# First squares of x on ScalarE and their sums on VectorE, in an eight-core decoder step

## The chip, the cores and the metric

The kernel runs on the 8 cores of one Trainium2 chip, one program on all of them, each with its own slice of the data. The metric is the device time of the slowest core, in microseconds (us).

## What is computed

One inference step of a 2-layer hybrid decoder in fp32: a prompt of 512 positions and 8 sample tokens, model width 1024. Each layer adds half of a gated feed-forward block, a mixer (layer 0: stick-breaking attention with a paged cache; layer 1: a causal convolution module), half of a second feed-forward block, and a gated per-layer embedding. What bears on the change is the very first step:

```python
def rmsnorm(x, g):
    xf = x.astype(jnp.float32)
    y = xf * lax.rsqrt(jnp.mean(xf * xf, axis=-1, keepdims=True) + RMS_EPS) * g
    return y.astype(x.dtype)

def swiglu(h, wg, wu, wd):
    return (jax.nn.silu(h @ wg) * (h @ wu)) @ wd

x += 0.5 * swiglu(rmsnorm(x, norm_ffn1[0]), ffn1_wg[0], ffn1_wu[0], ffn1_wd[0])
```

## The kernel before

Every core holds its window of 512 positions transposed, as x: 128 partitions by 8 blocks (KD) of 128 features, 512 columns each. The weights come as units of 128x2048 fp32 (1 MB) over the DMA queue of SyncE (SP), in the order of use, into a ring of four raw places. ScalarE rounds each unit to w_hi (`hi`, L924 to L934), VectorE subtracts to get w_lo (`lo`, L1305 to L1313), and TensorE computes each product in three matmuls, w_hi by h_hi, w_hi by h_lo and w_lo by h_hi (`window_tile`, L526 to L531). x itself, times the gain of the norm, is split in the same way: ScalarE makes h_hi (`normed_hi`, L936 to L938), VectorE h_lo (`normed_lo`, L1315 to L1319). The norm's factor is applied only behind the matmuls, when VectorE reads a gate or an up tile back (L1364, L1366) times r_bc.

A gate/up unit gives two tiles of 24 matmuls each (8 blocks by 3). Window tiles go round over six banks of PSUM, so tile o waits until VectorE has read tile o - 6 (`slot_free`, L533).

Unit 0 is treated apart. Its first half, its second half and x in four quarters of two blocks come first: the unit over SP's queue (L503 to L505), x over ScalarE's (L960). It is split in three pieces (FIRST_PIECES). ScalarE's order is: the first piece of w_hi, h_hi 0 to 7, two more pieces, three small DMAs (mask, page numbers and rows, L975 to L977), the split of unit 1 (L978), the split of unit 2 (L984), then `window_r(0)`. VectorE's is: the first piece of w_lo, h_lo 0 to 7, two more pieces, its share of the squares (L1347 to L1351), w_lo of unit 1 (L1352), two small preparations, w_lo of unit 2 (L1360), and then the first feature tile. SP waits for the second quarter of x (L506) before it issues unit 1, the constants (L514) and unit 2.

The factor r_bc needs the sum of squares of x over all features. GpSimd makes the squares of blocks 0 to 4 and sums them into acc (`squares(0, m)`, L1747 to L1764), VectorE those of blocks 5 to 7 into ur. Behind unit 0 TensorE adds both over the partitions with the constant matrix of ones (`stat(0)`, L552 to L562), each a matmul of fp32 that the records show as two. ScalarE makes r_bc of it with Ln and Exp (`window_r`, L940 to L949). After the first pass GpSimd copies two masks (L1765 to L1768), which VectorE waits for ahead of its first two products (L1370), and computes page indices. The second pass of `squares`, for the norm ahead of the attention, stays on GpSimd.

Of the kernel before, what the change touches and what calls it, by code (L numbers as in the profile page):

```python
# [19 lines left out]
F32 = mybir.dt.float32  # L20
# [3 lines left out]
ACT = mybir.ActivationFunctionType  # L24
ALU = mybir.AluOpType
# [3 lines left out]
P = 128  # L29
D = 1024  # L30
KD = D // P
FF = 2816
KF = FF // P
SEQ = 512
# [25 lines left out]
SPLIT = 3  # L60

FIRST_PIECES = ((0, UNIT // 2), (UNIT // 2, 3 * UNIT // 4), (3 * UNIT // 4, UNIT))
LATE = 5
NORMS = ("norm_ffn1", "norm_mix", "norm_ffn2", "norm_ple")


# [153 lines left out]
OUT_XT = 2 * KF + len(PARTS) * KD  # L220
# [10 lines left out]
def part_out(part):  # L231

    return 2 * FIRST[part] + part * KD
# [6 lines left out]
def build_program():  # L240
# [26 lines left out]
    with ctx:  # L267
# [33 lines left out]
        def stage_memory(start, *specs):  # L301
            with ExitStack() as stack:
                if start:
                    stack.enter_context(nc.sbuf_tensor(f"below_{specs[0][0]}", [P, start // 4], F32))
                return [stack.enter_context(nc.sbuf_tensor(n, s, d)) for n, s, d in specs]

        ROW = SEQ * 4
        R_H, R_A = KD * T * 4, 3 * KD * T * 4
# [4 lines left out]
            ("a_hi", [P, max(PARTS), SEQ], F32R), ("a_lo", [P, max(PARTS), SEQ], F32R), ("r_bc", [P, SEQ], F32), ("sq", [P, 2, SEQ], F32),  # L313
            ("gr", [P, 2, SEQ], F32), ("prod", [P, 2, SEQ], F32), ("acc", [P, SEQ], F32), ("ur", [P, SEQ], F32))

        before, = stage_memory(R_T + 5 * ROW, ("before", [P, P], F32))

        k_t, = stage_memory(0, ("k_t", [P, KD, SEQ], F32))
# [33 lines left out]
        ps = ctx.enter_context(nc.psum_tensor("ps", [P, 8, 512], F32))  # L352
# [10 lines left out]
        split_hi, split_lo, unit_used, out_done = (sem(n) for n in ("split_hi", "split_lo", "unit_used", "out_done"))  # L363
        told = {"unit_used": unit_used, "out_done": out_done}

        (const_ok, mask_ok, bias_ok, index_ok, h_hi_ok, h_lo_ok, sq_ok, acc_ok, late_ok, stat_mm, log_ok, r_ok, evac,
         silu_ok, prod_ok, a_hi_ok, a_lo_ok) = (sem(n) for n in (
            "const_ok", "mask_ok", "bias_ok", "index_ok", "h_hi_ok", "h_lo_ok", "sq_ok", "acc_ok", "late_ok", "stat_mm",
            "log_ok", "r_ok", "evac", "silu_ok", "prod_ok", "a_hi_ok", "a_lo_ok"))

        (tok_stat, tok_log, tok_r, qn_ok, qr_ok, qt_mm, qt_ok, k_sq, k_log, k_r, k_ok, v_mm, v_ok, vs_ok) = (sem(n) for n in (
# [18 lines left out]

        conv_out, k_out, v_out, vs_out, y_out = (sem(n) for n in ("conv_out", "k_out", "v_out", "vs_out", "y_out"))


        def banks_of(o):

# [104 lines left out]
        @block.sync  # L500
        def _(sp):
            half = UNIT // 2
            sp.dma_start(raw(0)[:, 0:half], weights[0][:, 0:half]).then_inc(gates_in, 16)  # L503
            sp.wait_ge(gates_in, 16)
            sp.dma_start(raw(0)[:, half:], weights[0][:, half:]).then_inc(raw_in[0], 16)  # L505
            sp.wait_ge(x_in[1], 16)  # L506
            for u in range(1, UNITS):
                if u == MORE_FROM:
                    sp.wait_ge(unit_used, U_OUT)
                if RAW_BEFORE[u] is not None:  # L510
                    raw_free(sp, RAW_BEFORE[u])
                sp.dma_start(raw(u), weights[u]).then_inc(raw_in[RAW_PLACE[u]], 16)
                if u == 1:
                    sp.dma_start(con[:, :], consts).then_inc(const_in, 16)  # L514
            for b in range(2):
                sp.wait_ge(x_ok, 12 + b + 1)
                sp.dma_start(out_y[:, b * NB:(b + 1) * NB], x_tok[:, b * NB:(b + 1) * NB]).then_inc(y_out, 16)
            sp.wait_ge(y_out, 32)
            sp.wait_ge(k_out, 32)
            sp.wait_ge(v_out, 32)  # L520
            sp.wait_ge(vs_out, 16)
# [3 lines left out]
        def _(pe):  # L525
# [25 lines left out]

            def stat(n):  # L552

                sums = [acc]
                pe.wait_ge(acc_ok, LATE + n * KD)
                if n == 0:
                    pe.wait_ge(const_in, 16)
                    pe.wait_ge(late_ok, 2 * (KD - LATE) - 1)
                    sums.append(ur)
                for part in sums:  # L560
                    ins = pe.matmul(ps[:, 6, :], ones, part[:, :], start=part is acc, stop=part is sums[-1])
                ins.then_inc(stat_mm, 1)  # L562


            piece_starts = [start for start, _ in FIRST_PIECES]
# [355 lines left out]
        def _(act):  # L921
# [50 lines left out]
            first_hi(1)  # L972
            first_hi(2)
            made[0] += 1
            act.dma_start(before[:, :], mask).then_inc(before_in, 16)  # L975
            act.dma_start(page_t[:, :], pages).then_inc(page_in, 16)
            act.dma_start(row_t[:, :], rows).then_inc(page_in, 16)  # L977
            hi()  # L978


            for part, tiles in enumerate(PARTS):
                for f in range(tiles):
                    q, o = FIRST[part] + f, part_out(part) + 2 * f
                    hi()  # L984
                    if q == 0:
                        act.wait_ge(const_ok, 3)
                        window_r(0)
                        act.preload_act_table_set(SILUS)
                    act.wait_ge(evac, o + 1)
                    act.activation(gr[:, q % 2, :], gr[:, q % 2, :], ACT.Silu).then_inc(silu_ok, 1)  # L990
                    act.wait_ge(prod_ok, q + 1)
                    if part and f == 0:
                        wait_out(act, part_out(part) - 1)
                    act.activation(a_hi[:, f, :], prod[:, q % 2, :], ACT.Copy).then_inc(a_hi_ok, 1)  # L994
                o0, units = part_out(part) + 2 * tiles, tiles * KD // 16
                for u in range(units):
                    hi()
                    for m in range(16 * u // tiles, 16 * (u + 1) // tiles):
                        if part == len(PARTS) - 1:
                            act.wait_ge(evac, o0 + m + 1)  # L1000
                            normed_hi(("norm_mix", 0), m)
                            if m % 4 == 3:
                                act.wait_ge(h_hi_ok, KD + m + 1)
                                act.activation(h_hi[:, m - 3:m + 1, SEQ:T], h_hi[:, m - 3:m + 1, 0:NS], ACT.Copy).then_inc(hi_copied, 1)
# [297 lines left out]
        def _(dve):  # L1302
# [41 lines left out]
            first_lo_part(2)  # L1344
            made[0] += 1

            dve.tensor_tensor(ur[:, :], x[:, LATE, 0:SEQ], x[:, LATE, 0:SEQ], ALU.mult).then_inc(late_ok, 1)  # L1347
            for n, m in enumerate(range(LATE + 1, KD)):
                dve.tensor_tensor(gr[:, n % 2, :], x[:, m, 0:SEQ], x[:, m, 0:SEQ], ALU.mult).then_inc(late_ok, 1)
                dve.wait_ge(late_ok, 2 * n + 2)  # L1350
                dve.tensor_tensor(ur[:, :], ur[:, :], gr[:, n % 2, :], ALU.add).then_inc(late_ok, 1)  # L1351
            lo()  # L1352
            dve.tensor_scalar(qg[:, :], vec[:, COL_QG:COL_QG + 1], HD ** -0.5, None, ALU.mult).then_inc(bias_ok, 1)
            dve.tensor_scalar(minus_bias[:, :], vec[:, COL_BIAS:COL_BIAS + NH], -1.0, None, ALU.mult).then_inc(bias_ok, 1)
# [2 lines left out]
            for part, tiles in enumerate(PARTS):  # L1357
                for f in range(tiles):
                    q, o = FIRST[part] + f, part_out(part) + 2 * f
                    lo()  # L1360
                    if q == 0:
                        dve.wait_ge(r_ok, 1)
                    wait_out(dve, o)
                    dve.tensor_tensor(gr[:, q % 2, :], slot(o), r_bc[:, :], ALU.mult).then_inc(evac, 1)  # L1364
                    wait_out(dve, o + 1)
                    dve.tensor_tensor(ur[:, :], slot(o + 1), r_bc[:, :], ALU.mult).then_inc(evac, 1)  # L1366
                    dve.wait_ge(evac, o + 2)
                    dve.wait_ge(silu_ok, q + 1)
                    if q < 2:
                        dve.wait_ge(mask_ok, 2)  # L1370
                    dve.tensor_tensor(prod[:, q % 2, :], gr[:, q % 2, :], ur[:, :], ALU.mult).then_inc(prod_ok, 1)  # L1371
                    dve.wait_ge(a_hi_ok, q + 1)
                    dve.tensor_tensor(a_lo[:, f, :], prod[:, q % 2, :], a_hi[:, f, :].bitcast(F32), ALU.subtract).then_inc(a_lo_ok, 1)
# [368 lines left out]
        def _(pool):  # L1742
# [1 line left out]
            pool.memset(eps[:, 1:2], LN_EPS).then_inc(const_ok, 1)  # L1744
            pool.memset(zero[:, :], 0.0).then_inc(const_ok, 1)

            def squares(n, m):  # L1747
                if n:
                    pool.wait_ge(evac, OUT_XT - KD + m + 1)
                else:  # L1750
                    pool.wait_ge(x_in[m // 2], 16)
                if m == 0:
                    if n:
                        pool.wait_ge(stat_mm, 1)
                    pool.tensor_tensor(acc[:, :], x[:, 0, 0:SEQ], x[:, 0, 0:SEQ], ALU.mult).then_inc(acc_ok, 1)
                    return
                before_it = LATE * n + m
                pool.tensor_tensor(sq[:, m % 2, :], x[:, m, 0:SEQ], x[:, m, 0:SEQ], ALU.mult).then_inc(sq_ok, 1)
                pool.wait_ge(sq_ok, before_it - n)
                pool.wait_ge(acc_ok, before_it)  # L1760
                pool.tensor_tensor(acc[:, :], acc[:, :], sq[:, m % 2, :], ALU.add).then_inc(acc_ok, 1)

            for m in range(LATE):
                squares(0, m)  # L1764
            pool.wait_ge(const_in, 16)  # L1765
            pool.tensor_copy(ident_b[:, :], ident).then_inc(mask_ok, 1)
            pool.wait_ge(before_in, 16)
# [3 lines left out]
            pool.wait_ge(index_ok, 1)  # L1771
            pool.tensor_tensor(index[:, :], index[:, :], row_t[:, :], ALU.add).then_inc(index_ok, 1)
            for m in range(KD):
                squares(1, m)


            pool.wait_ge(index_ok, 2)
# [202 lines left out]
```

## Time and profile before

| | us |
|---|---|
| median of 3 runs | 980.17 (971.64 to 986.94) |
| the profiled execution, its own time | 968.9 |
| its span (first to last instruction, core 4, the slowest) | 967.0 |
| spans of the eight cores | 959.1 to 967.0 |
| TensorE matmuls busy | 912.4 (94%) |
| VectorE, ScalarE, GpSimd busy | 659.4, 485.7, 140.2 |

The profile is that of one execution and of its slowest core. Its span leaves out the 1.9 us of the execution that lie around the instructions. A row such as `9.01 11.76 DVE L1318 ... x8` tells the start in us, how long the merged instructions take, the engine, the line of the kernel and the output and input tiles; in brackets stands for how long the engine was idle before and what ended this. PE is TensorE, DVE VectorE, ACT ScalarE, POOL GpSimd, and SPq or ACTq an engine's queue of DMA issues.

### The profile page before, as it was taken

The page shows a single profiled execution, that of the slowest core. Times are in us where ns is not written, and L with a number is a line of the kernel's source. Part 1 is how long each engine was busy: PE and PEld are TensorE (multiplying, and loading weights), DVE is VectorE, ACT ScalarE, POOL GpSimd, SP SyncE. Part 2 cuts the span into 40 slices and gives each one's busy share as a digit, 9 for nine tenths or more (in the row PEclk, how much of TensorE's full clock was granted, in tenths as well). Part 3 has the DMA queues.
Part 4 walks back from the last instruction along what each step waited for, and adds up shares of the span by engine and source line. Part 5 has one row for each costly group of instructions (what it writes and reads, how often), then busy time and mean ns, then how long its engine had stood idle before and what let it go on. Part 6 is the DMA issues. An engine that isn't in the chain of part 4 may idle for free.

```text
span 967.0 us, 11701 instructions; the slowest of 8 cores (959.1 to 967.0 us)
## 1 busy us (share of the span) xinstructions
PE 912.4 (94%) x4052; PEld 672.9 (70%) x4052; DVE 659.4 (68%) x533; ACT 485.7 (50%) x502; POOL 140.2 (15%) x83
## 2 busy tenths in 40 slices
PE   4999999999999999999889899999999998699997
PEld 2788888888888888666666666766667655466774
DVE  6644433444434456866699478899998878788996
ACT  3422212222212223555646368778777656477775
POOL 5200000000000016145489010000000016000000
PEclk9999999999999999999899699999999999699999
DMA  8533222232222232723435889999999999299993
GB/s 270 188 99 119 87 87 87 93 114 99 87 90 84 98 121 88 237 99 121 148 107 139 206 232 339 343 343 335 339 340 343 338 339 278 38 320 342 343 334 124
DMA packets 31721, 191.93 MB, mean 198 GB/s; under 512 B 5760, under 2 KB 6080, under 8 KB 10032
## 3 DMA queue, kind: packets, MB, share of 16 engines
q1 hardware_dynamic: 24992, 179.06, 54.8%
q0 software_dynamic: 2624, 9.33, 3.8%
q10 hardware_dynamic: 4048, 2.80, 1.1%
q8 instruction: 34, 0.56, 0.2%
q14 instruction: 23, 0.19, 0.1%
HBM read 189.87 MB, written 1.30 MB: 198 GB/s over the span
## 4 chain that ended last, share of the span: by engine, by line
PE 70%; DVE 11%; DMA 8%; issue 4%; ACT 3%; POOL 2%; ACTq 1%; DVEq 0%; POOLq 0%; SPq 0%
PE ps L530 42%; PE ps L603 23%; DVE w_lo L1312 5%; DMA w_raw<-weights 4%; DMA page<-cache_k,index 3%; ACT w_hi L934 2%; PE ps L614 2%; POOL page L1789 2%; DMA x<-xt 1%; DVE y_raw L1675 1%; DVE sg_p L1441 1%; PE ps L710 1%; PE ps L728 1%; PE ps L805 0%; DVE sg_m L1435 0%
## 5 line engine op out<-in xcount | busy, mean ns | idle before, releaser
L1312 DVE TENSOR_TENSOR w_lo<-w_raw,w_hi 128x2048 fp32r<-128x2048 f32 x107 | 244.2, 2291 | 61.2 <-ACT w_hi L934 60.4
L934 ACT ACTIVATE w_hi<-w_raw 128x2048 fp32r<-128x2048 f32 x107 | 204.0, 1911 | 118.5 <-PE ps L530 81.1
L530 PE MATMUL ps<-h_hi,w_hi 128*128 128x512 f32 x480 | 194.7, 406 | 13.5 <-DVE h_lo L1318 12.7
L530 PE MATMUL ps<-h_hi,w_lo 128*128 128x512 f32 x480 | 191.8, 400 | 0.0
L530 PE MATMUL ps<-h_lo,w_hi 128*128 128x512 f32 x480 | 191.6, 399 | 0.0
L1312 DVE TENSOR_TENSOR w_lo<-w_more,w_hi 128x2048 fp32r<-128x2048 f32 x57 | 129.7, 2288 | 16.2 <-ACT w_hi L934 15.4
L603 PE MATMUL ps<-w_hi,n_hi 128*96 128x512 f32 x312 | 124.6, 399 | 9.5 <-DVE n_lo L1550 5.8
L934 ACT ACTIVATE w_hi<-w_more 128x2048 fp32r<-128x2048 f32 x57 | 108.9, 1915 | 29.3 <-PE ps L603 23.0
L603 PE MATMUL ps<-w_hi,n_lo 128*96 128x512 f32 x312 | 123.1, 395 | 0.0
L603 PE MATMUL ps<-w_lo,n_hi 128*96 128x512 f32 x312 | 122.5, 393 | 0.0
L530 PEld LDWEIGHTS ps<-h_hi,w_hi 128*128 128x128 f32 x480 | 91.5, 191 | 39.1 <-issue 18.5
L530 PEld LDWEIGHTS ps<-h_lo,w_hi 128*128 128x128 f32 x480 | 91.7, 191 | 21.3 <-issue 0.7
L530 PEld LDWEIGHTS ps<-h_hi,w_lo 128*128 128x128 f32 x480 | 91.5, 191 | 20.9
L603 PEld LDWEIGHTS ps<-w_hi,n_hi 128*96 128x96 f32 x312 | 50.4, 161 | 35.7 <-issue 16.0
L1366 DVE TENSOR_TENSOR ur<-ps,r_bc 128x512 f32<-128x512 f32 x22 | 15.2, 691 | 83.4 <-PE ps L530 83.4
L530 PE MATMUL ps<-a_hi,w_hi 128*128 128x512 f32 x176 | 68.6, 390 | 0.0
L530 PE MATMUL ps<-a_lo,w_hi 128*128 128x512 f32 x176 | 68.5, 389 | 0.0
L530 PE MATMUL ps<-a_hi,w_lo 128*128 128x512 f32 x176 | 68.5, 389 | 0.0
L994 ACT ACTIVATE a_hi<-prod 128x512 fp32r<-128x512 f32 x22 | 13.9, 632 | 104.4 <-DVE prod L1371 104.4
L603 PEld LDWEIGHTS ps<-w_lo,n_hi 128*96 128x96 f32 x312 | 50.3, 161 | 22.1
L603 PEld LDWEIGHTS ps<-w_hi,n_lo 128*96 128x96 f32 x312 | 50.4, 161 | 19.2
L603 PE MATMUL ps<-w_hi,b_hi 128*96 128x512 f32 x132 | 52.7, 399 | 1.2 <-DVE w_lo L1312 0.9
(212 smaller groups left out, 1139.5 us busy)
## 6 DMA issues: line engine op xcount, KB each, us to landing
w_raw<-weights SPq DMA_DIRECT2D x109, 1024.0 KB, 12.8
w_more<-weights SPq DMA_DIRECT2D x60, 1024.0 KB, 16.6
x<-xt ACTq DMA_DIRECT2D x4, 512.0 KB, 9.3
w_raw<-weights SPq DMA_DIRECT2D x2, 512.0 KB, 7.1
con<-consts SPq DMA_DIRECT2D x1, 384.0 KB, 10.1
out_y<-x_tok SPq DMA_DIRECT2D x2, 192.0 KB, 2.1
out_k<-k_t ACTq DMA_DIRECT2D x1, 256.0 KB, 3.0
s_conv<-state POOLq DMA_DIRECT2D x1, 240.0 KB, 6.9
```

Of the source, the lines that this page charges most:

```text
L530: ins = pe.matmul(slot(o), wt[:, pair_slot(u), w], mv[:, k, 0:SEQ], start=first and n == 0, stop=last and n == 2)
L603: ins = pe.matmul(out, st[:, k, :], wt[:, pair_slot(u), w0:w0 + width], start=first and n == 0, stop=last and n == 2)
L614: ins = pe.matmul(ps[0:A, bank, 0:width], full[:, k, :], raw(u)[:, w0:w0 + width], start=first, stop=last)
L710: ins = pe.matmul(ps[head_rows(h), 7, 0:QN], v_tok[:, c, h * HD:(h + 1) * HD], a_t[:, h % 2, c, :], start=c == 0, stop=c == PG - 1)
L728: ins = pe.matmul(ps[:, banks_of(o), s * KD + m:s * KD + m + 1], value_sums[s][:, m * P:(m + 1) * P], ones[:, 0:1], start=True, stop=True)
L934: act.activation(w_hi[:, n % SPLIT, :], raw(u), ACT.Copy).then_inc(split_hi, 1)
L994: act.activation(a_hi[:, f, :], prod[:, q % 2, :], ACT.Copy).then_inc(a_hi_ok, 1)
L1312: dve.tensor_tensor(w_lo[:, n % SPLIT, :], raw(SPLITS[n]), w_hi[:, n % SPLIT, :].bitcast(F32), ALU.subtract).then_inc(split_lo, 1)
L1366: dve.tensor_tensor(ur[:, :], slot(o + 1), r_bc[:, :], ALU.mult).then_inc(evac, 1)
L1441: dve.tensor_tensor(p, p, sg_m[0:QN, h % 2, 1:SEQ], ALU.mult).then_inc(w_ok, 1)
L1675: dve.tensor_reduce(y_raw[:, k, HALO:QN], taps_g(k), AX.X, ALU.add).then_inc(red_ok, 1)
L1789: pool.tensor_tensor(page[:, g % 2, :], page[:, g % 2, :], q_bc[:, :], ALU.mult).then_inc(kq_ok, 1)
```

## The change

The squares of all eight blocks are made by ScalarE (`squared`), two ahead of the three small DMAs and the split of unit 1, three behind that split, and three behind the split of unit 2. VectorE adds them in pairs (`paired`, seven additions in a tree, the last one into acc): pair 0 ahead of w_lo of unit 1, pair 1 ahead of w_lo of unit 2, the other five behind it. The squares lie in acc, ur, sq, gr and two new rows, sq_more, which share memory with a_hi. GpSimd makes none of the first squares; its second pass stays. `stat(0)` is one matmul over acc. SP waits for the third quarter of x instead of the second before it issues unit 1, and issues the constants behind unit 2 instead of unit 1.

```diff
-LATE = 5
+        sq_more, = stage_memory(R_A, ("sq_more", [P, 2, SEQ], F32))
+        SQUARES = (acc[:, :], ur[:, :], sq[:, 0, :], sq[:, 1, :], gr[:, 0, :], gr[:, 1, :], sq_more[:, 0, :], sq_more[:, 1, :])
+        PAIRS = ((0, 1), (2, 3), (4, 5), (6, 7), (0, 2), (4, 6), (0, 4))
...
-            sp.wait_ge(x_in[1], 16)
+            sp.wait_ge(x_in[2], 16)
...
-                if u == 1:
+                if u == 2:
                     sp.dma_start(con[:, :], consts).then_inc(const_in, 16)
...
-                sums = [acc]
-                pe.wait_ge(acc_ok, LATE + n * KD)
                 if n == 0:
                     pe.wait_ge(const_in, 16)
-                    pe.wait_ge(late_ok, 2 * (KD - LATE) - 1)
-                    sums.append(ur)
-                for part in sums:
-                    ins = pe.matmul(ps[:, 6, :], ones, part[:, :], start=part is acc, stop=part is sums[-1])
-                ins.then_inc(stat_mm, 1)
+                    pe.wait_ge(pairs_ok, KD - 1)
+                else:
+                    pe.wait_ge(acc_ok, KD)
+                pe.matmul(ps[:, 6, :], ones, acc[:, :], start=True, stop=True).then_inc(stat_mm, 1)
...
+            def squared(first, last):
+                for m in range(first, last):
+                    act.activation(SQUARES[m], x[:, m, 0:SEQ], ACT.Square).then_inc(square_ok, 1)
+
+            squared(0, 2)
             act.dma_start(before[:, :], mask).then_inc(before_in, 16)
             act.dma_start(page_t[:, :], pages).then_inc(page_in, 16)
             act.dma_start(row_t[:, :], rows).then_inc(page_in, 16)
             hi()
+            squared(2, 5)
...
                     hi()
                     if q == 0:
+                        squared(5, KD)
                         act.wait_ge(const_ok, 3)
                         window_r(0)
...
-            dve.tensor_tensor(ur[:, :], x[:, LATE, 0:SEQ], x[:, LATE, 0:SEQ], ALU.mult).then_inc(late_ok, 1)
-            for n, m in enumerate(range(LATE + 1, KD)):
-                dve.tensor_tensor(gr[:, n % 2, :], x[:, m, 0:SEQ], x[:, m, 0:SEQ], ALU.mult).then_inc(late_ok, 1)
-                dve.wait_ge(late_ok, 2 * n + 2)
-                dve.tensor_tensor(ur[:, :], ur[:, :], gr[:, n % 2, :], ALU.add).then_inc(late_ok, 1)
+            def paired(n):
+                a, b = PAIRS[n]
+                if n < 4:
+                    dve.wait_ge(square_ok, b + 1)
+                else:
+                    dve.wait_ge(pairs_ok, (2, 4, 6)[n - 4])
+                dve.tensor_tensor(SQUARES[a], SQUARES[a], SQUARES[b], ALU.add).then_inc(pairs_ok, 1)
+
+            paired(0)
             lo()
...
+                    if q == 0:
+                        paired(1)
                     lo()
                     if q == 0:
+                        for n in range(2, len(PAIRS)):
+                            paired(n)
                         dve.wait_ge(r_ok, 1)
...
-            for m in range(LATE):
-                squares(0, m)
             pool.wait_ge(const_in, 16)
             pool.tensor_copy(ident_b[:, :], ident).then_inc(mask_ok, 1)
...
             for m in range(KD):
-                squares(1, m)
+                squares(m)
```

## Rows read from the trace of the kernel before

**Rows 1.** The page's part 4: the chain that ended last, by engine

```profile
PE 70%; DVE 11%; DMA 8%; issue 4%; ACT 3%; POOL 2%; ACTq 1%; DVEq 0%; POOLq 0%; SPq 0%
```

**Rows 2.** The chain of 0 to 80 us: start us, us, what

```profile
22.61 5.80 PE ps L530 x24
28.42 1.72 PE ps L561 x4
```

**Rows 3.** Busy time by stretch: us, then each engine's busy us and instructions, clock, DMA

```profile
30.00:386.00 356.00, 356.00 (x1546) 289.79 (x1545) 157.64 (x154) 95.28 (x89) 18.21 (x15) 1.00 0.28 101
```

**Rows 4.** Timeline of TensorE up to 29.7 us, and one of its waits: total, times, longest

```profile
13.76 0.63 PE L530 MATMUL ps<-h_lo,w_hi 128*128 128x512 f32 x1
14.18 0.62 PE L530 MATMUL ps<-h_hi,w_lo 128*128 128x512 f32 x1
...
14.95 0.40 PE L530 MATMUL ps<-h_lo,w_hi 128*128 128x512 f32 x1
15.19 0.39 PE L530 MATMUL ps<-h_hi,w_lo 128*128 128x512 f32 x1
...
28.25 1.02 PE L561 MATMUL ps<-acc,con 128*128 128x512 f32 x2
29.11 1.02 PE L561 MATMUL ps<-ur,con 128*128 128x512 f32 x2
...
PE ps L530 <- DVE h_lo L1318: 12.7, 5, 10.2
```

**Rows 5.** TensorE's timeline around its longest hole, and the stretches in and behind it

```profile
828.28 1.06 PE L882 MATMUL ps<-con,y_b 128*96 128x128 f32 x4 [7.65 <-ACT y_b L1239]
...
834.81 6.56 PE L614 MATMUL ps<-w_raw,c_f 128*96 128x512 f32 x8 [0.93 <-ACT c_f L1276]
...
822.00:823.00 1.00, 0.00 (x0) 0.00 (x0) 0.90 (x3) 0.00 (x0) 0.00 (x0) 1.00 0.60 21
824.00:825.00 1.00, 0.00 (x0) 0.00 (x0) 1.00 (x1) 0.07 (x1) 0.00 (x0) 0.50 0.75 28
...
841.00:842.00 1.00, 1.00 (x5) 0.57 (x4) 1.00 (x1) 0.00 (x0) 0.00 (x0) 1.00 0.00 0
```

**Rows 6.** Timeline of GpSimd: the last sum of its first pass

```profile
20.43 1.49 POOL L1761 TENSOR_TENSOR acc<-acc,sq 128x512 f32<-128x512 f32 x1 [0.20 <-POOL sq L1758]
```

**Rows 7.** Timeline of VectorE, at the start and in the stage where the window is normed again

```profile
9.01 11.76 DVE L1318 SCALAR_TENSOR_TENSOR h_lo<-x,vec,h_hi 128x512 fp32r<-128x512 f32 x8 [0.54 <-ACT h_hi L938]
...
23.68 0.68 DVE L1349 TENSOR_TENSOR gr<-x 128x512 f32<-128x512 f32 x1
24.47 0.69 DVE L1351 TENSOR_TENSOR ur<-ur,gr 128x512 f32<-128x512 f32 x1
...
26.48 2.28 DVE L1312 TENSOR_TENSOR w_lo<-w_raw,w_hi 128x2048 fp32r<-128x2048 f32 x1
28.68 0.15 DVE L1353 TENSOR_SCALAR qg<-vec 128x1 f32<-128x1 f32 x1
...
368.28 0.80 DVE L1318 SCALAR_TENSOR_TENSOR h_lo<-x,vec,h_hi 128x512 fp32r<-128x512 f32 x1 [0.93 <-ACT h_hi L938]
369.00 0.68 DVE L1382 SCALAR_TENSOR_TENSOR x<-ps,x 128x512 f32<-128x512 f32 x1
```

**Rows 8.** Timeline of ScalarE, from the third quarter of x to the split of unit 2

```profile
10.12 1.33 ACT L938 ACTIVATE h_hi<-x,vec 128x512 fp32r<-128x512 f32 x2 [0.62 <-DMA x<-xt]
13.23 1.34 ACT L938 ACTIVATE h_hi<-x,vec 128x512 fp32r<-128x512 f32 x2 [1.77 <-DMA x<-xt]
16.00 0.72 ACT L938 ACTIVATE h_hi<-x,vec 128x512 fp32r<-128x512 f32 x1 [1.43 <-DMA x<-xt]
...
17.24 1.14 ACT L965 ACTIVATE w_hi<-w_raw 128x512 fp32r<-128x512 f32 x2
...
23.96 1.92 ACT L934 ACTIVATE w_hi<-w_raw 128x2048 fp32r<-128x2048 f32 x1 [2.35 <-DMA w_raw<-weights]
```

**Rows 9.** DMA issues in 10.9 to 12 us: KB, us to landing

```profile
w_raw<-weights SPq DMA_DIRECT2D x1, 1024.0 KB, 12.9
```

**Rows 10.** Busy time in 14.5 to 22.6 us, columns as in rows 3

```profile
14.50:22.60 8.10, 4.80 (x16) 2.45 (x16) 8.10 (x6) 4.36 (x6) 7.69 (x6) 1.00 0.98 347
```

More of the change, by code:

```diff
@@ L364, in build_program @@
         told = {"unit_used": unit_used, "out_done": out_done}
-        (const_ok, mask_ok, bias_ok, index_ok, h_hi_ok, h_lo_ok, sq_ok, acc_ok, late_ok, stat_mm, log_ok, r_ok, evac,
+        (const_ok, mask_ok, bias_ok, index_ok, h_hi_ok, h_lo_ok, sq_ok, acc_ok, square_ok, pairs_ok, stat_mm, log_ok, r_ok, evac,
          silu_ok, prod_ok, a_hi_ok, a_lo_ok) = (sem(n) for n in (
-            "const_ok", "mask_ok", "bias_ok", "index_ok", "h_hi_ok", "h_lo_ok", "sq_ok", "acc_ok", "late_ok", "stat_mm",
+            "const_ok", "mask_ok", "bias_ok", "index_ok", "h_hi_ok", "h_lo_ok", "sq_ok", "acc_ok", "square_ok", "pairs_ok", "stat_mm",
             "log_ok", "r_ok", "evac", "silu_ok", "prod_ok", "a_hi_ok", "a_lo_ok"))
@@ L1745, in _, with squares @@
             pool.memset(zero[:, :], 0.0).then_inc(const_ok, 1)
[L1747 to L1751, printed above, removed]
+            def squares(m):
+                pool.wait_ge(evac, OUT_XT - KD + m + 1)
                 if m == 0:
-                    if n:
-                        pool.wait_ge(stat_mm, 1)
+                    pool.wait_ge(stat_mm, 1)
                     pool.tensor_tensor(acc[:, :], x[:, 0, 0:SEQ], x[:, 0, 0:SEQ], ALU.mult).then_inc(acc_ok, 1)
                     return
-                before_it = LATE * n + m
                 pool.tensor_tensor(sq[:, m % 2, :], x[:, m, 0:SEQ], x[:, m, 0:SEQ], ALU.mult).then_inc(sq_ok, 1)
-                pool.wait_ge(sq_ok, before_it - n)
-                pool.wait_ge(acc_ok, before_it)
+                pool.wait_ge(sq_ok, m)
+                pool.wait_ge(acc_ok, m)
                 pool.tensor_tensor(acc[:, :], acc[:, :], sq[:, m % 2, :], ALU.add).then_inc(acc_ok, 1)
-            for m in range(LATE):
-                squares(0, m)
             pool.wait_ge(const_in, 16)
```

## The prediction

> **What bounds the kernel now.** I read the page's chain first, then the chain of the first 80 us in order of time, because every edit of the diff lies ahead of the first gated feature tile. TensorE carries 70% of the whole chain [rows 1]. Within the first 80 us the chain runs over the load of x, h_lo and the split of unit 0 on VectorE, and from 22.61 on it is nothing but matmuls, of which 1.72 us are the statistics [rows 2]. The stretch from 30 to 386 us shows TensorE busy for all of its 356 us [rows 3]. So a change at the start is worth what it moves the moment from which TensorE runs through, plus what it adds to or takes from the matmuls there. I found no later step with a time of its own that could absorb a shift: each load waits for a split or for a used unit, and the work of the other engines hangs on TensorE's tiles.
>
> **The clock at that moment.** TensorE waits 10.2 us for the first h_lo and then runs matmuls 0.42 us apart (14.18 behind 13.76); from 14.5 us on they are 0.24 us apart (15.19 behind 14.95) [rows 4]. These are the 1.2 and the 2.4 GHz level, though the granted clock reads 1.00 at both. Later the trace has one long hole: TensorE idle for 7.65 us ahead of the matmul at 828.28, with the granted clock at 1.00 in 822 to 823, 0.50 in 824 to 825 and 1.00 again in 841 to 842; dense work had started again at 834.81 [rows 5].
>
> **The change, part by part.**
>
> *GpSimd's squares go.* GpSimd makes five squares and four sums, one behind the other, the last of 1.49 us up to 21.9 [rows 6]. In that stretch the eight h_lo of VectorE take 11.76 us, 1.47 us each [rows 7]. Where GpSimd only touches it, the same h_lo takes 0.80 us with the next instruction 0.72 us behind [rows 7], and a product of x with itself takes 0.68 us at 23.68, when GpSimd stands still [rows 7]. I take 0.72 us from start to start for h_lo and 0.60 for a piece or a sum. The bounds are 0.60 and today's 1.47. The Trainium skill, GPSIMD Engine Reference, Key points, says that GpSimd shares its SBUF interfaces with VectorE and contends with instructions that have two SBUF inputs; this trace agrees (0.80 against 1.47 us), and without such a contention the part would be worth nothing (the last rival).
>
> *Where unit 0 then ends on TensorE.* The last quarter of x arrives at 16.00 us [rows 8]. SP now waits for the third quarter (13.23) instead of the second, whose arrival released unit 1, the constants and unit 2 [rows 8]. So the last quarter has the DMA engines to itself and unit 0; I say 15.2 us (bounds: 16.0 unchanged, 14.7 for the 0.52 MB of it alone at 347 GB/s behind 13.2 [rows 10]). From the first h_hi of that quarter to the end of the last piece of w_hi are 2.38 us (16.00 to 18.38) [rows 8], so ScalarE is free at 17.6. On VectorE the last two h_lo start at 15.95 and 16.7, the pieces of w_lo at 17.45 and 18.05; the first ends at 18.05 + 0.1. TensorE today starts the second tile behind that piece at 22.61 [rows 2]; with the same 0.1 us from one engine to the next it would at 18.25, that is 4.36 us earlier, and would reach the statistics at 28.25 - 4.36 = 23.9 us instead of 28.25 [rows 4].
>
> *One statistics matmul instead of two.* Each costs 0.86 us (28.25 to 29.11) [rows 4]. This takes 0.86 us off TensorE.
>
> *The sum is now the last product of a chain of three engines.* Read in program order: ScalarE makes squares 0 and 1, splits unit 1, squares 2 to 4, splits unit 2, squares 5 to 7. VectorE adds pair 0, subtracts unit 1, adds pair 1, subtracts unit 2, and only then adds pairs 2 to 6, after which TensorE may make the statistics, ahead of unit 1. So the statistics wait for the arrival of unit 2, behind which they stood free until now (acc and ur are done when VectorE goes on to w_lo at 26.48, before TensorE gets there at 28.25 [rows 4, 7]). Unit 2 is split from 23.96 us after a wait of 2.35 us for its load [rows 8]. With the constants' 0.39 MB behind it, at 347 GB/s [rows 10], it is 1.13 us earlier: 22.8. Bounds: ScalarE cannot come to it before 22.0 (squares 0 and 1 from 17.6 at 0.52 us each, as the two pieces of w_hi in 1.14 [rows 8]; the split of unit 1 at 1.8; three squares), and if the 3.1 us by which SP issues later (the wait of ScalarE for the third quarter, 1.77 us, and the two h_hi ahead of it, 1.33 us [rows 8]) are lost in full it is 25.9. Then: split 22.8 to 24.7 (1.92), VectorE's subtraction 24.77, its next instruction 2.20 us later as today (26.48 to 28.68) [rows 7, 8], 26.97. Five sums: four steps of 0.60 with the last one 0.19 more, since it waits for the one before (23.68 to 24.47 is 0.79) [rows 7], start at 29.56, end at 30.25. Squares 5 to 7 end at 26.3 and the squares' 0.62 us hide behind the subtraction. The statistics start at 30.35 (29.55 to 33.45 by the bounds).
>
> *The sum on the path.* At full clock unit 1 would follow at 30.35 + 0.86 = 31.2 us, against 28.25 + 1.72 = 29.97 now: 1.24 us later. TensorE is idle from 23.9 to 30.35, 6.5 us; in the hole of rows 5 the granted clock was down to 0.50 before the next matmul came. So the statistics and the head of unit 1 run at the low level. At the kernel's start it took 4.3 us of matmuls (10.2 to 14.5) until the level rose [rows 4], half of which, 2.15 us, is lost against full speed; bounds 0 and 3.1 (half of 834.81 to 841, rows 5). In all +3.4 us; with the bounds +0.4 to +7.4. By the Trainium skill's rule for this (TensorE: Matmul & The Clock Gate, HAM oscillation), a wait between bursts of matmuls lets the clock fall to half, so that the next burst starts cold. By it the sum is +3.4 us, without it +1.2 (the first rival); this trace agrees, with 0.50 granted at 824 us.
>
> *At no cost.* The constants come at about 24 us, before 30.35, and GpSimd's mask copies after them; VectorE asks for these at its first product, behind the statistics, and the first tile of TensorE that needs a bank back from VectorE is that of unit 3, 96 matmuls or 22 us behind them. The masks' and page numbers' DMAs stand behind two squares, about 1 us. Without this cover a late mask would hold TensorE by as much as it is late. The squares' overlay on a_hi, ur, sq and gr is read before these are written.
>
> **The sum.** Profiled execution: span 967.0 + 3.4 = 970.4, its own time 968.9 + 3.4 = 972.3 us. The median of the three runs stands 11.3 us above that execution, and they spread from 971.6 to 986.9, so on that scale I predict 980.2 + 3.4 = 983.6 us.
>
> **Rivals.**
> - *The clock stays up* through the hole. For it: it stayed up through four waits for h_lo that make 2.5 us together [rows 4], and the trace has the fall only once. Against it: rows 5. +1.2 us, 981.4.
> - *Unit 2 comes late.* SP issues 3.1 us later and nothing is won back; the statistics start at 33.45. For it: today unit 2 takes 12.9 us from issue to landing [rows 9]. Against: the engines are 98% busy in 14.5 to 22.6 us [rows 10], so bytes and not issues set the arrival. +6.5 us, 986.7.
> - *Not slower: the sums are in time.* If the pairs were done before TensorE is through unit 0 (23.9 us), both savings would stand: -4.36 - 0.86 = -5.2 us, 975.0. It decides by the start of the statistics: below 26.95 us the change gains with a low clock, below 29.1 without. For it: GpSimd's chain, which ended at 21.9 us, is gone, and a step costs VectorE 0.60 us instead. Against: the subtraction of unit 2 stands ahead of five sums on VectorE, which puts 29.55 us as the floor.
> - *GpSimd is not what slows h_lo.* Then TensorE reaches the statistics at 28.2 as now, the hole is 2 us, the clock stays: +1.2 us, 981.4. Against: 0.80 and 1.47 us for one instruction [rows 7].
>
> **How the numbers follow.** Forecast 0.62, clock stays 0.13, unit 2 late 0.11, sums in time 0.08, GpSimd not the cause 0.06. All cases lie between -5.2 and +7.4 us, under 1% of the time, and the runs' own spread (15 us) is wider than any of them; so the range is 983.6 with some 8 us on either side, 975 to 991.5, which takes in the gaining case's value at its edge. A measurement of this kernel can tell about 2%, 19.6 us, from no change; no case reaches it: faster 0.01, same 0.97, slower 0.02.
>
> **What would show each step.** In the changed kernel's profile h_lo should take 0.6 to 0.8 us and TensorE's second tile start near 18.3 us; ScalarE's split of unit 2 should start at 22 to 24 us; VectorE should run five sums right behind w_lo of unit 2; TensorE should be idle for 5 to 8 us ahead of one statistics matmul near 30 us, named as waiting for VectorE's sum; and the matmuls after it should be 0.43 us apart for some 4 us. The span's part up to unit 1's last matmul should be 3 to 4 us longer. I am wrong if the statistics start before 27 us, if the matmuls behind them are 0.23 us apart at once, or if a later stage moves by more than these few us.

## The result and the profile after

The changed kernel takes 976.5 us (median of 22 runs, 974.9 to 994.2); the kernel before, measured beside it, 972.7 us (22 runs; the three shown ahead of the prediction are the first of them). The ratio is 1.0047, 95% interval 1.0026 to 1.0068: slower by 4.6 us, and within 2%. In some executions two or more cores show a mean granted clock below 0.97 and the time is 8 us or more longer: the ratios leave the longest of these out and the mean core spans below leave all of them out, and on one of the chips, where cores 0 to 3 had 0.91 to 0.93 in every run (the kernel before took 1000.8 us there), four kernels are read only up to the marker explained below, where the two halves of the chip agree.

The two profiled executions lie further apart than the medians: 968.9 us before, 978.0 after (span 976.4 us, core 7). 968.9 is below each of the 22 runs of the kernel before (the lowest took 969.5), so these 9.1 us are not what the change costs.

The chain of the page, after, and the busy time of 30 to 386 us on its core, 7:

```profile
PE 64%; DMA 13%; DVE 11%; issue 5%; ACT 4%; POOL 1%; ACTq 0%; DVEq 0%; SPq 0%; POOLq 0%
```

```profile
30.00:386.00 356.00, 351.57 (x1517) 285.63 (x1518) 156.44 (x154) 94.38 (x87) 13.33 (x13) 0.99 0.29 101
```

TensorE was busy for all of these 356 us before [rows 3]; now 4.43 us are missing, and the granted clock is 0.99. Both come from the first 40 us. VectorE's timeline there:

```profile
12.57 2.75 DVE L1327 SCALAR_TENSOR_TENSOR h_lo<-x,vec,h_hi 128x512 fp32r<-128x512 f32 x4 [0.78 <-ACT h_hi L939]
...
19.40 1.29 DVE L1347 TENSOR_TENSOR w_lo<-w_raw,w_hi 128x512 fp32r<-128x512 f32 x2
20.77 0.69 DVE L1362 TENSOR_TENSOR acc<-acc,ur 128x512 f32<-128x512 f32 x1
24.18 2.29 DVE L1321 TENSOR_TENSOR w_lo<-w_raw,w_hi 128x2048 fp32r<-128x2048 f32 x1 [2.72 <-ACT w_hi L935]
...
28.61 2.29 DVE L1321 TENSOR_TENSOR w_lo<-w_raw,w_hi 128x2048 fp32r<-128x2048 f32 x1 [1.40 <-ACT w_hi L935]
30.82 0.78 DVE L1362 TENSOR_TENSOR gr<-gr 128x512 f32<-128x512 f32 x1
...
33.60 0.69 DVE L1362 TENSOR_TENSOR acc<-acc,gr 128x512 f32<-128x512 f32 x1
```

Four h_lo take 2.75 us, 0.69 each, where they took 1.47 [rows 7]: GpSimd is gone from beside them. VectorE then stands idle for 2.72 us until unit 1 is split and for 1.40 us until unit 2 is, and only then come the five sums. TensorE and ScalarE, same core:

```profile
34.43 2.05 PE L563 MATMUL ps<-acc,con 128*128 128x512 f32 x2 [7.86 <-DVE acc L1362]
35.49 1.42 PE L534 MATMUL ps<-h_hi,w_hi 128*128 128x512 f32 x1
36.70 0.63 PE L534 MATMUL ps<-h_lo,w_hi 128*128 128x512 f32 x1
37.13 0.60 PE L534 MATMUL ps<-h_hi,w_lo 128*128 128x512 f32 x1
37.56 0.42 PE L534 MATMUL ps<-h_hi,w_hi 128*128 128x512 f32 x1
37.81 0.39 PE L534 MATMUL ps<-h_lo,w_hi 128*128 128x512 f32 x1
```

```profile
26.60 1.91 ACT L935 ACTIVATE w_hi<-w_raw 128x2048 fp32r<-128x2048 f32 x1 [0.96 <-DMA w_raw<-weights]
```

The only other wait of TensorE in the first 40 us on this core is that for the first h_lo:

```profile
PE ps L534 <- DVE h_lo L1327: 13.6, 1, 13.6
```

On five of the eight cores (1, 2, 4, 5 and 7) it is so: VectorE now keeps ahead of TensorE, and unit 0 ends when TensorE is through its own 48 matmuls. Before, TensorE waited for VectorE at seven or eight places on every core.

The statistics are one matmul (two records), 7.86 us after the last product of unit 0, released by the last sum. From their start to that of the second matmul of unit 1 (36.70) it takes 2.27 us, where one statistics matmul and the same step took 1.09 before (29.11 to 30.20); the next two matmuls start 0.43 us behind each other, and from 37.56 on it is 0.23 to 0.25. The stretches of this core give the clock (columns as in rows 3, so the clock is the third number from the right):

```profile
28.00:30.00 2.00, 0.00 (x0) 0.00 (x0) 1.39 (x1) 2.00 (x4) 1.16 (x1) 1.00 1.02 312
30.00:32.00 2.00, 0.00 (x0) 0.00 (x0) 2.00 (x3) 1.35 (x2) 1.75 (x2) 0.69 0.92 292
32.00:34.00 2.00, 0.00 (x0) 0.00 (x0) 1.90 (x4) 0.00 (x0) 0.00 (x0) 0.50 0.97 357
34.00:36.00 2.00, 1.57 (x3) 0.84 (x3) 0.29 (x1) 0.00 (x0) 0.44 (x2) 0.50 1.05 352
```

**A marker for the start.** The last of the 22 products at line 1366 (1383 in the changed kernel), which VectorE makes when the last gate/up unit of the window is through, is read on all eight cores of each profile. Its mean moves by less than half a us between two profiles of one kernel, which the time of a run does not, since the slowest core of one run also carries what the later stages add by chance. Means over the eight cores, in us:

| | before | after |
|---|---|---|
| VectorE's last h_lo of the start ends | 22.5 | 18.8 |
| TensorE's second tile starts | 24.4 | 20.2 |
| TensorE's last matmul of unit 0 ends | 30.2 | 25.9 |
| the statistics start | 30.0 (28.3 to 32.1) | 32.7 (30.3 to 35.0) |
| TensorE idle ahead of them | none | 6.8 (5.4 to 8.7) |
| ScalarE starts to split unit 2 | 24.6 (23.6 to 26.0) | 25.0 (22.6 to 27.3) |
| marker | 353.2 | 356.8 |

Unit 2 has two groups of cores: 22.6 to 23.2 us on four of them, 26.6 to 27.3 on the other four.

### The profile page after: what moved, and what is told of

Its sections match the earlier page's. It is cut to its first block, busy times and chain, and to the rows that moved or that the text cites. A ratio compares the mean times of both kernels' runs of the same rounds, so it can differ in the third digit from the quotient of the medians.

```text
span 976.4 us, 11689 instructions; the slowest of 8 cores (965.5 to 976.4 us)
## 1 busy us (share of the span) xinstructions
PE 911.2 (93%) x4050; PEld 672.3 (69%) x4050; DVE 652.6 (67%) x535; ACT 490.5 (50%) x510; POOL 124.0 (13%) x74
## 4 chain that ended last, share of the span: by engine, by line
PE 64%; DMA 13%; DVE 11%; issue 5%; ACT 4%; POOL 1%; ACTq 0%; DVEq 0%; SPq 0%; POOLq 0%
PE ps L534 41%; PE ps L604 17%; DMA w_raw<-weights 7%; DVE w_lo L1321 5%; DMA page<-cache_k,index 3%; ACT w_hi L935 2%; DMA w_more<-weights 2%; PE ps L615 2%; POOL page L1799 1%; DMA x<-xt 1%; DVE y_raw L1692 1%; DVE sg_p L1458 1%; PE ps L711 1%; PE ps L729 0%; DVE sg_m L1452 0%
## 5 line engine op out<-in xcount | busy, mean ns | idle before, releaser
L1321 DVE TENSOR_TENSOR w_lo<-w_more,w_hi 128x2048 fp32r<-128x2048 f32 x57 | 129.7, 2288 | 18.3 <-ACT w_hi L935 17.6
L1383 DVE TENSOR_TENSOR ur<-ps,r_bc 128x512 f32<-128x512 f32 x22 | 15.2, 691 | 84.7 <-PE ps L534 84.7
L604 PEld LDWEIGHTS ps<-w_hi,n_lo 128*96 128x96 f32 x312 | 50.4, 161 | 18.8
```

The costliest lines, as they stand in the source:

```text
L604: ins = pe.matmul(out, st[:, k, :], wt[:, pair_slot(u), w0:w0 + width], start=first and n == 0, stop=last and n == 2)
L1321: dve.tensor_tensor(w_lo[:, n % SPLIT, :], raw(SPLITS[n]), w_hi[:, n % SPLIT, :].bitcast(F32), ALU.subtract).then_inc(split_lo, 1)
```

## The experiments

"Before" is the kernel before, run beside each on the same chip. The marker of the kernel before is 353.2 and, in a second profile, 352.8. The last column is steadier than the ratio, since it does not take the slowest core alone: the span of a core, averaged over the eight cores and over the runs of a kernel, less the same for the kernel before beside it. Its standard error is 0.3 to 0.4 us. For the first measurement the spans of the kernel before are not on record.

| run | marker | ratio to before (95%) | mean core span, less before's |
|---|---|---|---|
| changed kernel | 356.8 | 1.0047 (1.0026 to 1.0068) | not on record |
| the same, again | 357.2 | 1.0029 (0.9979 to 1.0079) | +3.5 |
| SP's edits undone | 357.1 | 1.0021 (0.9981 to 1.0061) | +4.1 |
| SP waits for the second quarter | 355.8 | 1.0065 (1.004 to 1.009) | +3.8 |
| the same, again | 356.0 | 1.0034 (0.999 to 1.0078) | +3.0 |
| matmuls in the hole | 354.3 | 1.0032 (1.0014 to 1.0051) | +2.2 |
| GpSimd beside | 358.2 | see text | |
| sums ahead of unit 1 | 349.7 | 0.9982 (0.9963 to 1.0001) | -2.3 |
| statistics behind unit 1 | 347.9 | 0.9959 (0.9936 to 0.9981) | -4.4 |
| the same, SP's edits undone | 347.9 | 0.9953 (0.9915 to 0.9991) | -3.9 |
| before with SP's edits | 352.8 | see text | |
| before, statistics behind unit 1 | 353.8 | see text | |

Marker and mean core span agree within some 1 us. Where they differ, in five of the eight rows, the whole execution is 1 us longer than the marker says; what costs this behind the marker is not shown.

### The statistics behind unit 1

```diff
-                    if u == 0:
+                    if u == 1:
                         stat(0)
```

> The changed kernel with one thing moved: TensorE makes the statistics' matmul behind unit 1 instead of ahead of it. Theory (the loss is TensorE waiting for a sum that hangs on the arrival of unit 2): the hole of 5.4 to 8.7 us ahead of the statistics goes, unit 1 starts within 1.5 us of the end of unit 0, the matmuls of unit 1 stay 0.23 us apart, and the earlier end of unit 0 (25.4 to 27 us instead of 28.2 to 32.1) counts: 3 to 6 us under the kernel before, ratio 0.994 to 0.997. Rival (the loss of 4.6 us lies in later stages, where the two profiles also differ by some 4 us behind unit 2): the ratio stays at 1.002 or above although the hole is gone.

964.8 us against 969.9, ratio 0.9959: the hole is gone and with it the loss. TensorE's only wait of the first 60 us on the profile's core 7 is that for the first h_lo, and the clock stays up:

```profile
PE ps L534 <- DVE h_lo L1327: 13.6, 1, 13.6
```

```profile
38.03 1.02 PE L563 MATMUL ps<-acc,con 128*128 128x512 f32 x2
38.48 0.80 PE L534 MATMUL ps<-h_hi,w_hi 128*128 128x512 f32 x1
```

The marker is 347.9, that is 5.3 us below the kernel before. One moved line turns the loss of 3.6 us into a gain of 5.3, so the wait for the sum, with the low clock behind it, cost the change 8.9 us at the marker, and 7.9 over the whole execution (+3.5 to -4.4). The other theory, a loss in later stages, is out as the main cause.

### The statistics behind unit 1 in the kernel before

> The kernel before with TensorE making the two matmuls of the statistics behind unit 1. Theory (the gain of that order in the changed kernel is the gain of the change's other parts, let through): TensorE has no hole there before, so nothing moves; ratio 0.999 to 1.001. Rival (the order itself gains): 0.997 or less.

This is one of the four kernels that are read only up to the marker, with the two others that are marked "see text" and the second profile of before. Marker 353.8: nothing gained, 0.6 to 1.0 us lost against the two profiles of before. TensorE now waits for w_lo of unit 1, which the two statistics matmuls had covered (core 4):

```profile
PE ps L530 <- DVE w_lo L1312: 0.6, 1, 0.6
```

So the order is worth nothing by itself; it lets through what the other parts of the change give.

### Matmuls in the hole

```diff
                 if n == 0:
-                    pe.wait_ge(const_in, 16)
+                    for count, (told_by, value) in ((8, (split_hi, 2)), (5, (pairs_ok, 3)), (8, (const_in, 16))):
+                        for _ in range(count):
+                            pe.matmul(ps[:, 7, :], w_hi[:, 0, 0:P], h_hi[:, 0, 0:SEQ], start=True, stop=True)
+                        pe.wait_ge(told_by, value)
                     pe.wait_ge(pairs_ok, KD - 1)
```

> The changed kernel with 21 matmuls of 128x512 more on TensorE inside the hole, in three groups; what they write to the free PSUM bank is read by nobody. They change no wait. Theory (the low clock behind the hole costs 2 to 3 us of the 4.6): the statistics' matmul takes 0.6 us per record instead of 2.04 for the two, the matmuls of unit 1 are 0.23 us apart from the first on, 1.5 to 3 us less than the changed kernel, ratio to the kernel before 1.002 to 1.003. Rival (the clock costs nothing that lasts): the time stays at 1.0047, or rises by up to 1 us because the groups delay the statistics on the cores with the shorter hole.

Ratio 1.0032, marker 354.3, 2.5 us below the changed kernel (1.3 by the mean core spans, +2.2 against +3.5). From the start of the statistics to the gate and up tiles of unit 1 read back (the second product of the marker's line) it takes 12.35 us on every core here and 14.1 on the mean of the changed kernel: 1.8 us are the clock (2.0 in its second profile). The rest of the 2.5 us is that the statistics started 0.7 us earlier in this profile, at 31.9. The rows of core 5, and the same two of the changed kernel's core 5:

```profile
33.58 1.10 PE L566 MATMUL ps<-acc,con 128*128 128x512 f32 x2 [0.59 <-DVE acc L1365]
34.11 0.80 PE L534 MATMUL ps<-h_hi,w_hi 128*128 128x512 f32 x1
```

```profile
30.98 2.05 PE L563 MATMUL ps<-acc,con 128*128 128x512 f32 x2 [5.35 <-DVE acc L1362]
32.03 1.42 PE L534 MATMUL ps<-h_hi,w_hi 128*128 128x512 f32 x1
```

### All squares and sums ahead of unit 1

```diff
-            squared(0, 2)
+            squared(0, KD)
...
-            squared(2, 5)
...
-                        squared(5, KD)
...
-            paired(0)
+            for n in range(len(PAIRS)):
+                paired(n)
             lo()
...
-                    if q == 0:
-                        paired(1)
                     lo()
                     if q == 0:
-                        for n in range(2, len(PAIRS)):
-                            paired(n)
```

> The changed kernel with all eight squares on ScalarE and all seven sums on VectorE ahead of the split of unit 1. Theory (order on the two engines is what makes the sum late): the sums end at about 24.5 us, before TensorE is through unit 0, no hole ahead of the statistics; in its place the split of unit 1 ends at about 27.5 us, so TensorE waits 0 to 2 us for it, clock kept; 3 to 5 us under the kernel before, ratio 0.995 to 0.997. Rival (anything on ScalarE ahead of unit 1 costs as much as it saves): the hole moves to unit 1, 4 us or more, ratio 1.00 or above.

Marker 349.7: 3.5 us below the kernel before, as the theory had it at its low end; the ratio, 0.9982, is short of the 0.995 to 0.997 expected. The wait for w_lo of unit 1 that I named is there on three cores only (0, 5 and 7, 0.8 to 1.1 us). On the five others the statistics now wait for the constants, which SP issues behind unit 2 (core 4):

```profile
PE ps L563 <- DMA con<-consts: 1.9, 1, 1.9
```

On core 0 the clock fell after two short waits (rows of TensorE, then stretches):

```profile
23.85 0.39 PE L534 MATMUL ps<-h_hi,w_lo 128*128 128x512 f32 x1
24.91 1.10 PE L563 MATMUL ps<-acc,con 128*128 128x512 f32 x2 [0.67 <-DVE acc L1360]
27.11 0.67 PE L534 MATMUL ps<-h_hi,w_hi 128*128 128x512 f32 x1 [1.10 <-DVE w_lo L1319]
27.59 0.63 PE L534 MATMUL ps<-h_lo,w_hi 128*128 128x512 f32 x1
```

```profile
26.00:27.00 1.00, 0.01 (x1) 0.00 (x0) 1.00 (x3) 0.99 (x2) 0.00 (x0) 1.00 0.82 263
27.00:28.00 1.00, 0.89 (x2) 0.74 (x3) 1.00 (x3) 0.91 (x2) 0.00 (x0) 0.60 0.87 321
28.00:30.00 2.00, 2.00 (x6) 1.59 (x5) 2.00 (x3) 1.49 (x2) 0.40 (x2) 0.50 1.09 242
```

Core 7 had the same two waits, and its clock stayed at 1.00, with the matmuls behind them 0.23 us apart:

```profile
25.05 1.10 PE L563 MATMUL ps<-acc,con 128*128 128x512 f32 x2 [0.70 <-DVE acc L1360]
27.25 0.47 PE L534 MATMUL ps<-h_hi,w_hi 128*128 128x512 f32 x1 [1.11 <-DVE w_lo L1319]
27.56 0.39 PE L534 MATMUL ps<-h_lo,w_hi 128*128 128x512 f32 x1
27.79 0.40 PE L534 MATMUL ps<-h_hi,w_lo 128*128 128x512 f32 x1
```

### SP's two edits, one by one and together

```diff
-            sp.wait_ge(x_in[2], 16)
+            sp.wait_ge(x_in[1], 16)
```

> The changed kernel with SP waiting for the second quarter of x again, the constants still behind unit 2. Theory A (the later issue delays unit 2 on the cores where the third quarter lands at 15.4 us): ScalarE splits unit 2 at 22.5 to 24 us on all cores instead of 26.6 to 27.3 on half of them, the statistics start at 30 to 31.5 us everywhere, 2 to 4 us less than the changed kernel, ratio to the kernel before 1.001 to 1.003. Theory B (bytes set the arrival, as the prediction had it): no difference, unit 2 is split at 26 to 27 us on four cores, ratio 1.004 to 1.005.

> The changed kernel with SP waiting for the second quarter of x, once more, because its first ratio (1.0065) lay above the changed kernel's although its profile was 1.0 us shorter up to the last window product. If that profile tells the truth (SP's later issue costs about 1 us on the mean, 2 to 3 on the late cores): a ratio 0.001 to 0.003 below that of the changed kernel of this same call. If the issue does not matter: the two within 0.001 of each other or reversed again.

Both profiles say that theory A holds for the arrival: unit 2 is split at 23.3 and 24.0 us on the mean instead of 25.0, never later than 24.9, the statistics start at 31.0 and 31.7 instead of 32.7, and the marker is 355.8 and 356.0 against 356.8 and 357.2. So at the marker SP's later issue costs 1.1 us, where two profiles of one kernel differ by up to 0.4. The times do not show it: 1.0065 in the first measurement, and 1.0034 beside 1.0029 for the changed kernel in the second, "within 0.001 of each other". A difference of 1 us is below what these intervals can tell, and the mean core spans (+3.8 and +3.0, against +3.5 for the changed kernel) do not decide it either. 1.0065 (6.3 us) is more than the 2.6 us of its marker; by the mean core span of the same seven runs it is 3.8 us, so most of the excess lies in which core was the slowest.

With both edits undone, the constants again behind unit 1 as well:

> The changed kernel with both edits of SP undone: the squares, sums and the single statistics matmul alone. Theory (the order of ScalarE and VectorE makes the loss, unit 2 sizes it): unit 2 is split at 23.5 to 25.5 us as in the kernel before, the statistics start 7.6 us later, 31 to 33 us, on all cores, a hole of 5.5 to 7 us with the low clock behind it, the last window product 2.5 to 4 us later than in the kernel before; ratio 1.003 to 1.005. Rival (the DMA edits make the loss): ratio 0.999 or less.

The marker is 357.1: the constants ahead of unit 2 cost some 1.1 us, just what the earlier issue gave. Unit 2 is split at 25.1 us on the mean. The expectation was right in its hole (6.6 us on the mean); the ratio, 1.0021, lies below the 1.003 to 1.005 expected, within its interval, and unit 2 and the statistics came up to 1 us later than expected on some cores (26.3 and 34.0 us at the latest). The rival, that the edits of SP make the loss, is out.

The edits alone, in the kernel before:

> The kernel before with the two edits of SP alone: unit 1 behind the third quarter of x, the constants behind unit 2. Theory (the squares on ScalarE and VectorE make the loss, the DMA order only sizes it): unit 1 is split in time (24 us or before, while TensorE is busy with unit 0 until 28 to 32), the constants land at 24 to 28 us, within 1 us of when TensorE asks for them; ratio 0.999 to 1.002. Rival (the DMA order alone makes the loss): the constants or unit 1 come later than TensorE's end of unit 0, a hole of over 3 us, ratio 1.003 or more.

Marker 352.8, no change: TensorE asks for the constants at 29.7 us there and for unit 1 behind them, and both have come. The median was 1001.3 us beside 1000.8 for the kernel before.

And both undone in the kernel with the statistics behind unit 1:

> The changed kernel with the statistics behind unit 1 and both edits of SP undone. If the edits of SP help where the sum is out of the way (the last quarter of x has the DMA engines to itself): the last window product 0.5 to 1.5 us later than in the run with the statistics behind unit 1 (347.9 us), ratio to the kernel before 0.996 to 0.998. If they do nothing there, or harm: 347 to 348 us and 0.994 to 0.996.

The marker is 347.9 both with and without them: where nobody waits for the sum, SP's edits do nothing.

### GpSimd beside the changed kernel

```diff
+            rows3 = (page[:, 0, 0:SEQ], page[:, 0, SEQ:2 * SEQ], page[:, 1, 0:SEQ])
+            beside, steps = sem("beside"), 0
+            for m in range(5):
+                pool.wait_ge(x_in[m // 2], 16)
+                pool.tensor_tensor(rows3[m % 2 + 1 if m else 0], x[:, m, 0:SEQ], x[:, m, 0:SEQ], ALU.mult).then_inc(beside, 1)
...
+                    pool.tensor_tensor(rows3[0], rows3[0], rows3[m % 2 + 1], ALU.add).then_inc(beside, 1)
```

> The changed kernel with GpSimd making the nine squares and sums of before once more, into memory that nobody reads, at the time at which it made them before. Theory (GpSimd beside VectorE stretches h_lo, but this gain was eaten by the wait for the sum): h_lo takes 1.5 us instead of 0.7, TensorE ends unit 0 at 28 to 31 us, the statistics start where they do in the changed kernel within 1 us, the hole shrinks to 2 to 5 us, ratio 1.004 to 1.006, the same as the changed kernel. Rival (GpSimd is not what stretched h_lo): h_lo stays at 0.7 us.

VectorE's h_lo is back at 1.46 us (core 4):

```profile
10.13 11.67 DVE L1327 SCALAR_TENSOR_TENSOR h_lo<-x,vec,h_hi 128x512 fp32r<-128x512 f32 x8 [1.71 <-ACT h_hi L939]
```

TensorE ends unit 0 at 29.8 us on the mean, and the hole is 3.9 us on every core, because VectorE, not the DMA, now sets the sum. The statistics start at 33.7 us, 1.0 later, and the marker is 358.2. So of the 3.9 us by which unit 0 ends earlier without GpSimd's work (25.9 against 29.8) the changed kernel kept 1.4, where the expectation had it keep nothing. Behind the hole of 3.9 us the clock was low too (14.5 us from the statistics to the second product, against 12.35). The median was 1006.8 us beside 1000.8.

### The two kernels once more

> The kernel before, unchanged, as one more profile of it and as a measure of what two measurements of one kernel differ by. Every theory: ratio 1.000 with an interval of some 0.002 either way. What it tells apart: the mean over the cores of the last window product (line 1366) was 353.2 us before and 356.8 after, and the stretch from the last sg_p to the first y_raw 249.5 and 253.5 us. If the first number comes again within 0.7 us and the second lies near 250.7, as in the four other profiles, then 3.6 us of the change are made at the start and the rest of the difference of the two profiles was chance in the stage that waits for weights.

> The changed kernel, unchanged, once more. Every theory: ratio 1.003 to 1.007. What it tells: the mean over the cores of the last window product was 356.8 us in its first profile (353.2 and 352.8 in two of the kernel before); if it comes within 0.7 us of that again, the first 353 us carry 3.6 us of the loss, and the stretch from the last sg_p to the first y_raw, 253.5 us in the first profile, should be back near 251.

The markers repeat (352.8 after 353.2; 357.2 after 356.8). The kernel before repeated its time (1001.8 against 1000.8 us beside it). In the changed kernel, the stretch from the last sg_p to the first y_raw, where the weights' DMA is the limit, is 252.5 us on the mean of the cores, against 253.5 in its first profile, 249.5 in the first profile of before, and 250.7 to 252.4 in seven others. The expectation was "back near 251", so it is only halfway met. I can't tell a cost of 1 us in this stretch from chance; it stays open.

## Why the prediction was right or wrong

It was right on the mechanism and on the sign, and wrong in the level, in the arrival of unit 2, and in what ends unit 0. The change of 3.4 us, a ratio of 1.0035, is inside the measured interval; the number on record, 983.6 us, is 7.1 us above the 976.5 measured. The profiled execution, for which 972.3 us was forecast, took 978.0. That 3.4 us came so near is in part luck: misses of some 2 us in single steps cancelled, as told below.

- **The step that failed most** is in the sum: "so on that scale I predict 980.2 + 3.4 = 983.6 us". The median of three runs, 980.2, was 7.5 us above the kernel's median of 22, 972.7. Of those 22, 14 lie between 969.5 and 975.4, and two of the three shown were among the 8 above. The profiled execution (968.9) stood nearer. With the same 3.4 us on 972.7 it would have been 976.1. The range, 975.0 to 991.5, held the time only at its lower end, because it was laid around the three runs.
- **GpSimd's squares go: right.** 0.72 us were taken for h_lo, 0.69 measured, and 1.46 with GpSimd put back. The last rival is out. The Trainium skill (GPSIMD Engine Reference, Key points) names contention between GpSimd and VectorE instructions with two SBUF inputs; the runs agree, 1.46 against 0.69 us with GpSimd's work put back as the one thing changed.
- **Where unit 0 ends: right in sum, wrong in its parts.** 4.36 us earlier was forecast, 4.3 came (from 30.2 to 25.9). But the last quarter of x did not come at 15.2: ScalarE took it up at 15.9 to 17.2 us, against 15.9 to 17.5 before [rows 8]. And the second tile did not start "near 18.3 us" behind w_lo: it started at 19.1 to 21.4, 20.2 on the mean, and on five cores TensorE, once it had its first h_lo, waited for no other engine. The sum fits because core 4, from which the forecast counts, is the earliest of the eight: its second tile started at 22.6 before, that of the mean core at 24.4.
- **One statistics matmul: right.** 0.86 us forecast; 13.12 us from the statistics to the second product before, 12.35 with one matmul at full clock, so 0.77.
- **The arrival of unit 2: the term that was mis-sized.** "it is 1.13 us earlier: 22.8" took the time of one core, and an early one: over the cores of before it was 24.6. The gain of 1.1 us for the constants is right (357.1 to 356.0), but I weighed SP's later issue as costing nothing, with "bytes and not issues set the arrival", and the profiles give it 1.1 us at the marker and 1.1 to 1.7 us at the split of unit 2. The mean came to 25.0, on four cores to 26.6 to 27.3, beyond the bound of 25.9; there the rival "unit 2 comes late" is what happened. From the split of unit 2 to the statistics 7.55 us were forecast and 7.7 came, so the steps behind the arrival were right. The statistics were forecast for 30.35 and started at 32.7 on the mean, 2.3 us later. The forecast of the shift missed by less, 2.1 us (30.35 - 28.25) where 2.7 came, only because 28.25 is again the earliest core of before, 1.8 us ahead of the mean.
- **The clock: right in kind, some 0.3 us too high.** 2.15 us forecast, 1.8 and 2.0 measured. The rival in which it stays up is out.
- **The sum of the parts.** The later start, the one statistics matmul and the clock give 2.65 - 0.77 + 1.76 = 3.6 us; the marker moved by 3.6 and, in the second profile against the second of before, by 4.4. The ratio says 4.6 us (2.5 to 6.6), for the slowest core. The mean core span of the second measurement says 3.5, so for the changed kernel the loss at the start is the whole loss as far as it can be measured.
- **The gaining rival** was priced at -5.2 us and got 0.08 since the order forbids it. With the order changed by one line the marker gives -5.3, and the mean core span -4.4. Its price was right at the marker, and the order was the obstacle.

## What to carry to other kernels

Work taken off a slow engine pays only up to the next operand that the bounding engine asks for: read where in the program order of each engine the new producer stands, and which arrival stands ahead of it. A small result that is needed only later should be asked for only later; moving the statistics behind one more unit was worth 8.9 us here at the marker, more than twice what the change had lost. When an arrival is a term of the sum, take it from all cores, not from the one that the page shows, and take a kernel's level from more than three runs.

## What the runs showed of the hardware

- The granted clock fell not only in the long hole. On core 0 of the run with the sums first, TensorE was idle for 0.67 us, ran one statistics matmul, was idle for 1.10 us, and the clock went to 0.50 at 27.2 us (0.60 on the mean of 27 to 28). Core 7 of the same run was idle for 0.70 and 1.11 us in the same places and kept 1.00, and so did cores 3 and 4 with one wait of 2 us (1.00 on the mean of 24 to 36 us). So two short waits can lower the clock, and the same two can leave it; what decides between them these runs don't show. Behind the hole of 5.4 to 8.7 us in the changed kernel, and behind the one of 3.9 us with GpSimd beside, it was low on all eight cores. The waits of under 1 us ahead of 22.6 us in the kernel before did not lower it.
- Of four cores in the changed kernel (0, 3, 5, 6) unit 2 was split by 23.2 us, of the others (1, 2, 4, 7) from 26.6 on. In its second profile there were no two groups: the cores spread from 23.2 to 26.6 us, with no gap over 1.3 us. One profile's grouping of the cores is no property of the kernel.
